# Last quarter of the channel mixer ordered by tile of positions, on six more weight tiles, with single sums of squares at the seam and the end

## What was changed

In the last quarter ff1 and ff2 alternate by tile of positions: ff1 of tile t + 1, the norm of tile t - 1, ff2 of tile t. Since all eight weight tiles of the quarter are then in use at once, six of them get places of their own in the region CR (`at_place`), two stay in `wsl`. From the second quarter on ff1's float32 intermediate is `T`, not `Tf`. The norms at the seam (four tiles) and at the end (three of the four tiles) no longer add squares in pairs, and at the end no chunk goes to GpSimd. The scheduler's cost model gets a higher transfer rate with another latency, and a charge on VectorE while GpSimd computes.

```diff
@@ -144,6 +144,7 @@
         ready = [0.0] * len(ops)
         free = {e: 0.0 for e in ENGS}
         bus = 0.0
+        pooling_until = 0.0
         later = {e: [] for e in ENGS}
         can = {e: [] for e in ENGS}
         table = None
@@ -175,10 +176,14 @@
             if e == "act" and sets[op.tab] is not None and table not in sets[op.tab]:
                 cost += 1300
                 table = sets[op.tab][0]
+            if e == "dve" and pooling_until > now:
+                cost += min(cost, pooling_until - now)
             free[e] = now + cost
+            if e == "pool" and not op.dma and cost > 300:
+                pooling_until = now + cost
             if op.dma:
-                bus = max(bus, now + cost) + op.nbytes / 190.0
-                done = bus + 2000
+                bus = max(bus, now + cost) + op.nbytes / 260.0
+                done = max(bus + 1500, now + cost + 4000)
             else:
                 done = now + cost + op.lat
             streams[e].append(i)
@@ -1130,19 +1135,45 @@
             Tf = RR([place("Tf", [128, 512], F32, CR + 2048 * i) for i in range(4)])
             hid = place("hid", [128, 8, S], BF16, MR)
             last = l + 1 == n_layers
+            def at_place(name, at, src):
+                w = place(name, [128, 8, 256], BF16, at)
+                dma("pool", w[:, :, :].ap, src.rearrange("(kc p) n -> p kc n", p=128), [w[:, :, :]], [], 1048576)
+                return w
+
             for fg in range(4):
-                w1s = [] if fg else [Wts(full(w_ff1[l, :, q * 256:q * 256 + 256])) for q in range(4)]
-                for q, jj, t in ([(q, jj, t) for q in range(4) for jj, t in TORD] if fg else
-                                 [(q, jj, t) for t in range(NTT) for q in range(4) for jj in range(2)]):
-                    if True:
-                        if len(w1s) == q:
-                            w1s.append(Wts(full(w_ff1[l, :, fg * 1024 + q * 256:fg * 1024 + q * 256 + 256])))
-                        b = banks() if fg or t + 1 == NTT else bk7()
-                        proj(w1s[q], jj * 128, lambda dc: Asl(dc, t), b)
-                        t_ = Tf()
-                        act(t_[:, :], ps[:, b, :], AF.Relu)
-                        tt(hid[:, 2 * q + jj, t * TT:(t + 1) * TT], t_[:, :], t_[:, :], ALU.mult)
-                w2 = [Wts(full(w_ff2[l, fg * 1024:(fg + 1) * 1024, q * 256:q * 256 + 256])) for q in range(4)]
+                w1s = []
+
+                if fg == 3:
+                    w1s = [Wts(full(w_ff1[l, :, fg * 1024 + q * 256:fg * 1024 + q * 256 + 256])) for q in range(2)]
+                    w1s += [at_place("w1", CR + 8192 + 4096 * q, w_ff1[l, :, fg * 1024 + 512 + q * 256:fg * 1024 + 768 + q * 256])
+                            for q in range(2)]
+                    w2 = [at_place("w2", CR + 16384 + 4096 * q, w_ff2[l, fg * 1024:, q * 256:q * 256 + 256]) for q in range(4)]
+
+                def ff1(q, jj, t, bk):
+                    if len(w1s) == q:
+                        w1s.append(Wts(full(w_ff1[l, :, fg * 1024 + q * 256:fg * 1024 + q * 256 + 256])))
+                    b = bk()
+                    proj(w1s[q], jj * 128, lambda dc: Asl(dc, t), b)
+                    t_ = Tf() if fg == 0 else T()
+                    act(t_[:, :], ps[:, b, :], AF.Relu)
+                    tt(hid[:, 2 * q + jj, t * TT:(t + 1) * TT], t_[:, :], t_[:, :], ALU.mult)
+
+                def ff1_tile(t, bk=banks):
+                    for q in range(4):
+                        for jj in range(2):
+                            ff1(q, jj, t, bk)
+
+                if fg == 0:
+                    for t in range(NTT):
+                        ff1_tile(t, bk7 if t + 1 < NTT else banks)
+                elif fg < 3:
+                    for q in range(4):
+                        for jj, t in TORD:
+                            ff1(q, jj, t, banks)
+                if fg < 3:
+                    w2 = [Wts(full(w_ff2[l, fg * 1024:(fg + 1) * 1024, q * 256:q * 256 + 256])) for q in range(4)]
+                else:
+                    ff1_tile(0)
 
                 def ff2(j, t, c0=0, w=TT):
                     b = banks()
@@ -1161,19 +1192,23 @@
                     if not last:
                         for dc in range(8):
                             dma("sp", xs_t[dc, :, t * TT:(t + 1) * TT], xsl(dc, t).ap, [xsv(dc, t)], [xsl(dc, t)], 262144)
-                        norm_x(t, vb + VPL)
+                        norm_tile(lambda dc: xsl(dc, t), vb + VPL, lambda dc: Asl(dc, t))
                         return
                     part = lambda dc: xt[t][:, dc, c0:c0 + w]
-                    norm_tile(part, VPL * DEPTH, part, tw=w, aside=(1, 4, 6) if t >= 2 else (), pair=PAIR if t < 3 else ())
+                    norm_tile(part, VPL * DEPTH, part, tw=w, )
                     for dc in range(8):
                         dma("sp", outT[dc, :, t * TT + c0:t * TT + c0 + w], part(dc).ap, [], [part(dc)], 512 * w)
 
                 todo = None
                 for t in range(NTT):
                     for c0, w in (((0, 256), (256, 128), (384, 128)) if last and t + 1 == NTT else ((0, TT),)):
+                        if t + 1 < NTT:
+                            ff1_tile(t + 1)
+                        if todo is not None and not c0:
+                            after(*todo)
                         for j in range(8):
                             ff2(j, t, c0, w)
-                        if todo is not None:
+                        if c0:
                             after(*todo)
                         todo = (t, c0, w)
                 after(*todo)
```

## The computation

```python
def rmsnorm(x, g):
    xf = x.astype(jnp.float32)
    y = xf * lax.rsqrt(jnp.mean(xf * xf, axis=-1, keepdims=True) + EPS)
    return (y * g.astype(jnp.float32)).astype(x.dtype)

for l in range(DEPTH):
    # token mixers (pooling, forgetting attention, spatial gating), gates, memory cross-attention
    ...
    # squared-ReLU channel mixer
    hf = rmsnorm(x, norm_ffn_g[l])
    x = x + jnp.square(jax.nn.relu(hf @ w_ff1[l])) @ w_ff2[l]
return rmsnorm(x, final_norm_g)
```

## Baseline

| | |
|---|---|
| time, median of 3 | 2374.82 us (2372.71 to 2376.72) |
| profiled execution: time, span of the slowest core | 2377.74 us, 2376.2 us |
| busy: PE / DVE / ACT / POOL | 96% / 50% / 40% / 13% |
| chain that ended last | PE 90%, DVE 3%, ACT 3%, issue 2%, POOL 1% |

### Profiler output for the unedited kernel

One profiled execution on the slowest core, in us unless ns is written; L12 is line 12 of the kernel. 1 busy time (PEld: TensorE's weight loads), 2 busy tenths in 40 slices (PEclk: granted clock), 3 DMA queues, 4 the chain that ended last, 5 costly groups with the idle time before them and its releaser, 6 DMA issues.

```text
span 2376.2 us, 38028 instructions; the slowest of 8 cores (2368.2 to 2376.2 us)
## 1 busy us (share of the span) xinstructions
PE 2291.1 (96%) x13956; PEld 1142.7 (48%) x13956; DVE 1178.5 (50%) x1831; ACT 960.1 (40%) x1472; POOL 305.3 (13%) x310
## 2 busy tenths in 40 slices
PE   5899999999999999999999999999999999999996
PEld 1465654444444444444446656444444444444444
DVE  4446544444546634343584664544444564434347
ACT  4677662233544312112357868332354430302133
POOL 4200310001101200000130031000011000000002
PEclk8899999999999999999999999999999999999998
DMA  7321582224420232232352028333252013322304
GB/s 174 64 29 20 90 134 36 36 36 76 67 28 1 36 45 36 36 41 40 99 124 30 11 44 121 79 49 48 45 89 36 1 17 49 42 36 37 44 1 142
DMA packets 170292, 128.86 MB, mean 54 GB/s; under 512 B 6912, under 2 KB 143488, under 8 KB 170112
## 3 DMA queue, kind: packets, MB, share of 16 engines
q0 software_dynamic: 139680, 80.92, 26.6%
q1 hardware_dynamic: 30432, 45.51, 6.6%
HBM read 190.14 MB, written 16.78 MB: 87 GB/s over the span
## 4 chain that ended last, share of the span: by engine, by line
PE 90%; DVE 3%; ACT 3%; issue 2%; POOL 1%; DMA 0%; ACTq 0%; SPq 0%; DVEq 0%; POOLq 0%
PE ps L485 90%; ACT pb L436 1%; DVE A L449 1%; DVE sq L442 1%; POOL sB L442 0%; DVE x L449 0%; DVE dT L449 0%; DMA x<-xT 0%; DVE hm L449 0%; DVE kT L461 0%; ACT T L436 0%; ACT sq L436 0%; ACT P L436 0%; POOL sA L442 0%; DVE sA L442 0%
## 5 line engine op out<-in xcount | busy, mean ns | idle before, releaser
L485 PE MATMUL ps<-A,wsl 128*128 128x512 bf16 x3840 | 852.3, 380 | 1.2 <-DVE qT L456 1.2
L485 PEld LDWEIGHTS ps<-A,wsl 128*128 128x128 bf16 x3840 | 374.0, 98 | 447.3 <-issue 4.1
L485 PE MATMUL ps<-hid,wsl 128*128 128x512 bf16 (+2 forms) x2176 | 448.0, 368 | 5.3 <-DVE x L442 5.3
L436 ACT ACTIVATE Tf<-ps 128x512 f32<-128x512 f32 x256 | 151.9, 598 | 599.5 <-PE ps L485 591.4
L442 DVE TENSOR_TENSOR x<-ps,x 128x512 f32<-128x512 f32 (+2 forms) x336 | 220.6, 664 | 289.0 <-PE ps L485 288.7
L485 PEld LDWEIGHTS ps<-hid,wsl 128*128 128x128 bf16 x2176 | 209.9, 99 | 240.7 <-issue 5.5
L436 ACT ACTIVATE pb<-ps 128x1024 bf16<-128x1024 f32 (+1 forms) x320 | 276.0, 895 | 57.7 <-PE ps L485 55.9
L442 DVE TENSOR_TENSOR hid<-Tf 128x512 bf16<-128x512 f32 x256 | 175.0, 691 | 232.3 <-ACT Tf L436 232.3
L449 DVE SCALAR_TENSOR_TENSOR T<-T,ps 128x512 f32<-128x512 f32 x160 | 106.9, 686 | 264.3 <-PE ps L485 203.5
L436 ACT ACTIVATE T<-ps,halfb 128x512 f32<-128x512 f32 x128 | 87.9, 687 | 244.9 <-PE ps L485 241.8
L436 ACT ACTIVATE T<-x 128x512 f32<-128x512 f32 x152 | 89.6, 628 | 153.2 <-DVE sq L442 74.4
(11 more groups left out here) (135 smaller groups left out, 2167.1 us busy)
## 6 DMA issues: line engine op xcount, KB each, us to landing
wsl<-w_ff POOLq DMA_DIRECT2D x64, 512.0 KB, 5.9
x<-xT SPq DMA_DIRECT2D x64, 256.0 KB
wsl<-w_in POOLq DMA_DIRECT2D x30, 512.0 KB, 9.2
wsl<-w_xkv POOLq DMA_DIRECT2D x16, 512.0 KB, 11.8
xsave<-x SPq DMA_DIRECT2D x32, 256.0 KB
x<-xsave SPq DMA_DIRECT2D x32, 256.0 KB
wsq<-w_qkv POOLq DMA_DIRECT2D x24, 256.0 KB, 6.5
outT<-x SPq DMA_DIRECT2D x24, 256.0 KB
```

The costliest lines, as they stand in the source:

```text
L436: P.add("act", [lambda h: h.activation(out=o, in_=i_, func=func, scale=sc, bias=bi)], [out], [in_] + more, 175 + 0.833 * size(out) + 90 * ...
L485: fns.append(lambda h, o=o, l_=l_, r_=r_, start=start, stop=stop, kw=kw: h.matmul(o, lhsT=l_, rhs=r_, start=start, stop=stop, **kw))
```

## Expected

TensorE was taken to bound the kernel where the change acts, VectorE the tail. Terms -7.5 + 1.7 - 1.5 + 3.4 = -3.9 us, with perhaps 1 us more gain from freer weight slots, gave 2370 us, range 2363 to 2379.

## On the chip

New time over old: 0.996, so close to no change.

The kernel with the change took 2365.37 us (median of 6 runs) against 2376.06 us before (6 runs): a ratio of 0.996, interval 0.9948 to 0.9972. Two of the runs before (2776.54 and 2816.25 us) and one after (2595.93 us) were slow ones; the ratio is that of the others, whose medians are 2375.11 and 2365.24 us, 9.9 us apart. In the profiled execution the slowest core's span fell from 2376.2 to 2363.5 us, and the cores drew apart: 2368.2 to 2376.2 us before, 2347.9 to 2363.5 us after.

The account below looks back on a forecast made before the run.

Parts of the forecast that it names:

- the sum: Whole kernel: -7.5 us in the tail, +1.7 and +3.4 for added matmuls, -1.5 of seam idle time, giving -3.9 us.
- the strongest way to a slower kernel: Attention stages reordered by changed scheduler costs, next layer's q and k tiles waiting: 2382 us at 12 us; slower 0.15.
- the feared waits: Reordered attention stages, and q and k tiles waiting for the last ff2: 12 us of new waits would give 2382 us.
- the tail behind the third tile's ff2: End of the kernel, from about 2335 us, bound by VectorE: about 7.5 us shorter.
- the sum matmuls ahead of it: End: added sum-of-squares matmuls at 0.214 us cost 2.6 us, 0.9 falling into idle time; 1.7 in the total.
- the final-norm multiplies: Tail on VectorE: 13 at 1.122 us, 13.7 us, become eight at 0.686 us, 5.5 us: 8.2 us less.
- pair sums: Tail: three leave VectorE, about 2 us saved at 0.686 us each.
- chunks come back: Tail: the last parts' nine chunks return from GpSimd to VectorE, adding 2.9 us.
- idle time back: Seam of the layers: 1.5 us regained of TensorE's 2.57 us of idle time.
- added matmuls: Seam of the layers: more sum-of-squares matmuls, as norms make 8 instead of 4, at 0.214 us each, cost 3.4 us.
- The next layer's q and k tiles: Behind the seam: lying on the new weight tiles, they wait for the last ff2, part of a 12 us risk.

## Afterwards

### Why the prediction was right on the end and missed the start

The forecast was 2370 us with 2363 to 2379 as its range, a gain of some 4 to 5 us; the kernel took 2365.37 us against 2376.06, ratio 0.996 (0.9948 to 0.9972). That this lies inside the range is owed to the range's width: the larger part of the gain comes from a place to which the sum gave no term. The main cause is not the channel mixer but the scheduler's new costs. The change also alters the costs by which the scheduler orders the whole program (a higher transfer rate with another latency, and a charge on VectorE while GpSimd computes), and that alone, with nothing else changed, brings the first softmax exponential forward from 90.5 to 81.2 us (medians of the cores). In the changed kernel it is 80.6 us: 9.9 of the 14.8 us by which the median core's span fell. With the old costs put back the changed kernel starts attention at 91.0 us again, and of 14.8 us only 3.1 are left. Ahead of attention TensorE runs the same matmuls in both kernels and idles 25.9 us instead of 35.6 (medians).

**The step that failed.** The prediction named the new costs only as a risk, the strongest way to a slower kernel, through attention stages put in another order. It gave them no term in the sum and looked at no row of the first 100 us. There TensorE waited 14.5 us for normed tiles, against 2.57 us of idle time at the seam. With the new costs the sums of squares of the fourth tile run ahead of the third tile's projections, not behind them; the fourth tile's rstd, on which its projections wait, is done at 59.5 in place of 75.4 us. It takes both new costs: the transfer lines alone leave the first exponential at 90.7 us, the charge alone at 90.8. Why the scheduler turns the order round only with both was not followed. From the first exponential to the last quarter of layer 2 the changed kernel takes as long as before, 2143.3 us, so the feared waits did not come, in sum.

**Part of the start is given back.** Attention's first matmul moved forward by 13.2 us (89.6 to 76.4, medians), its exponential by 9.9. On ScalarE the square of the memory tile now stands ahead of the exponential, where before it stood behind it, and on most cores it waits for a load. ScalarE's timeline in the changed kernel, slowest core:

```profile
84.34 0.42 ACT L441 ACTIVATE sq<-mT 128x256 bf16<-128x256 f32 x1 [5.39 <-DMA mT<-memT]
84.78 0.64 ACT L441 ACTIVATE ps<-ps,negbf 8x512 f32<-8x512 f32 x1
85.37 1.69 ACT L441 ACTIVATE pb<-ps 128x1024 bf16<-128x1024 f32 x2
```

and the fastest core, where the load had landed:

```profile
74.72 0.42 ACT L441 ACTIVATE sq<-mT 128x256 bf16<-128x256 f32 x1
75.16 0.64 ACT L441 ACTIVATE ps<-ps,negbf 8x512 f32<-8x512 f32 x1
75.74 1.69 ACT L441 ACTIVATE pb<-ps 128x1024 bf16<-128x1024 f32 x2
```

The cores draw apart: attention's first matmul starts at 73.5 to 79.0 us by core (88.0 to 90.2 before), and with this wait the first exponential at 75.7 to 85.4 us (88.8 to 91.0 before). The metric is the slowest core, which in the profiled execution gains 12.7 us and not the median core's 14.8; over the runs of the result the time fell by 9.9 us.

The traces show what goes with this parting of the cores. GpSimd's second multiply in the third tile's norm, slowest and fastest core:

```profile
56.32 5.59 POOL L447 TENSOR_TENSOR A<-T,rstd 128x512 bf16<-128x512 f32 x1 [0.49 <-POOL A L447]
```

```profile
51.77 1.27 POOL L447 TENSOR_TENSOR A<-T,rstd 128x512 bf16<-128x512 f32 x1 [0.48 <-POOL A L447]
```

It takes 5.1 to 5.6 us on four cores, beside VectorE's multiplies of the same norm, and 1.3 us on the other four. Behind it GpSimd clears parts of the k tiles, on these SyncE's transfers into k wait (up to 8.2 us at a time on the slowest core, 3.4 on the fastest), and the six later loads of the memory tile stand behind those in SyncE's queue: issued from 80.0 us on the slowest core, from 70.5 on the fastest. By the profile, the square of the memory tile waits 5.0 to 5.7 us for its load on the four cores with the long multiply and 0 to 2.0 us on the others. In all four kernels here with both new costs, those that start early, the long multiply (16 of 32 cores) goes with a wait of 5.0 to 7.3 us, the short one with 0 to 3.5. No run takes the long multiply away, so its price in the time is not shown.

**The end: right size, wrong credit.** The prediction put the tail behind the third tile's ff2 at 7.5 us less, and the sum matmuls ahead of it at 1.7 us more. Measured (medians): the tail up to the last write of x went from 34.1 to 25.5 us, 8.6 less, and the way from the last quarter's first square to it from 95.4 to 97.6 us, 2.2 more. The last stores took 1.6 us more (6.7 to 8.3), a term that the sum lacked and that was not traced to its cause; together 4.8 us. The slowest cores' tails, before and after (start:end, then PE, PEld, DVE, ACT, POOL, granted clock, DMA, GB/s):

```profile
2334.72:2369.49 34.77, 23.27 (x225) 18.51 (x222) 29.01 (x56) 18.31 (x52) 13.34 (x14) 0.78 0.48 165
```

```profile
2329.11:2354.57 25.46, 19.61 (x224) 16.28 (x222) 20.20 (x57) 12.02 (x37) 0.00 (x0) 0.96 0.40 130
```

The prediction called the tail bound by VectorE, and credited a good part of the gain to the final-norm multiplies speeding up from 1.122 to 0.686 us without GpSimd: 3.5 us for eight, with 2 us of pair sums gone and 2.9 us of chunks come back, 2.6 us in all. VectorE's work did shrink by about that: with pair sums and GpSimd's slices put back the multiplies take 1.183 us in place of 0.744, and VectorE is busy 23.0 us of the tail in place of 20.2 (medians). But the tail is then 26.3 us, only 0.8 more: VectorE idles 3.3 us of it in place of 5.3. With GpSimd away but all ff1 ahead of ff2, two tiles' multiplies still lie in the tail and it is 31.6 us, 1.4 more than beside GpSimd. So of 2.8 us less work on VectorE only 0.8 became time with the order by tile, and none without it. (These runs exchange multiplies, chunks and sums together; the faster multiplies alone were not tried.) The order by tile, which moves the second tile's norm out of the tail, makes the difference: with the new costs it takes the tail from 30.2 to 26.3 us beside GpSimd, and from 31.6 to 25.5 us without. Nor is it free: it lengthens the way ahead of the tail from 95.0 to 96.5 us and from 95.9 to 97.6 us, so that 2.4 and 4.4 us remain. Here the prediction miscounted. It put 8 more sum matmuls ahead of the tail, 1.7 us; the trace has 17 in place of 5 from the last quarter's first square to the third tile's last ff2 matmul, since all eight of the second tile's sums come forward, and 12 at 0.214 us are 2.6 us. The new costs alone take 0.3 us off this way (95.4 to 95.0), which leaves the 2.2 measured.

A term that the sum lacked lies in TensorE itself. It idles 11.8 us of the tail before and 5.8 after; the other 2.6 us of the tail's 8.6 are busy time, 22.3 and 19.7 us for about the same number of matmuls (225 and 224 above), at a mean granted clock of 0.77 to 0.83 by core before and 0.91 to 0.97 after. That the clock makes this difference fits the rows and was not tried by itself.

The kernel with pairs and slices put back ends 1.9 us sooner behind the last quarter's first square (129.5 against 131.4 us), 1.6 of it in the last stores. The new costs alone shorten the tail as well (34.1 to 30.2 us), and they do so through the charge on VectorE beside GpSimd (30.2 us with that charge alone); the gains of the costs and of the order overlap and do not add.

The slowdown itself is as a rule has it: the Trainium skill's page "SBUF — State Buffer", section "Who interferes with whom", says that a VectorE instruction with two SBUF inputs contends with a GpSimd instruction that reads SBUF. The traces agree, with 1.122 us beside GpSimd and 0.744 us without it; what they add is that this price was not what set the end.

**The seam: near the forecast, by another way.** The prediction gave 1.5 us of idle time back for 3.4 us of added matmuls, 1.9 us more. Measured: the stretch from the last quarter's first square of layer 1 to the second layer's first exponential went from 146.5 to 146.0 us, the first 40 exponentials behind it from 48.4 to 49.9 us, 1.0 us more; over both, TensorE idles 1.6 us in place of 3.4. But the added matmuls hardly lengthen it: with the pair sums put back, and so 16 matmuls fewer, it is only 0.3 us shorter, and TensorE idles 4.6 us. They fill time in which TensorE would wait. The new costs alone make this stretch 2.9 us longer, the change with the old costs 0.2. The next layer's q and k tiles, which lie on the new weight tiles, brought no wait that shows: TensorE waits there for exponentials (0.8 us on the slowest core) and for no load. So of the sum, -3.9 us, the end and the seam gave -4.8 and +1.0; that this agrees so closely is in part luck, since the tail gave 1.1 us more than forecast, the seam cost 0.9 less, and the sums ahead of the tail (0.5 more) and the last stores (1.6) took that back.

### What to carry to other kernels

Where a change touches the costs of a scheduler that orders the whole program, read the waits of the whole program first, and price the stretch where the bounding engine waits most, however far it lies from the change. Before crediting a faster instruction at the end of a kernel, ask which work is still in the tail: moving one tile's norm out of it was worth 4 to 6 us of the tail (2.4 to 4.4 us net of TensorE's time ahead of it), while new norms with multiplies a third faster gave 0.8 us with that order and cost 1.4 without. A gain at the start counts only as far as the slowest core gets it: here a GpSimd multiply of 5 us on half of the cores went with a late load there.

### What the runs showed of the hardware

The same multiplies on VectorE and GpSimd cost the one engine or the other 2 to 4 us. Both kernels run six VectorE multiplies and two GpSimd multiplies of the second tile's norm side by side, with starts less than 0.1 us apart. Before, VectorE and GpSimd (start, length, what, idle before):

```profile
38.89 6.19 DVE L449 SCALAR_TENSOR_TENSOR A<-x,vecs,rstd 128x512 bf16<-128x512 f32 x6 [4.84 <-ACT rstd L436]
```

```profile
38.94 2.94 POOL L442 TENSOR_TENSOR A<-T,rstd 128x512 bf16<-128x512 f32 x2 [7.47 <-ACT rstd L436]
```

After:

```profile
39.26 4.04 DVE L454 SCALAR_TENSOR_TENSOR A<-x,vecs,rstd 128x512 bf16<-128x512 f32 x6
```

```profile
39.17 6.67 POOL L447 TENSOR_TENSOR A<-T,rstd 128x512 bf16<-128x512 f32 x2 [8.18 <-ACT rstd L441]
```

Before, VectorE pays (6.19 us for its six, against 4.04 after); after, GpSimd pays (6.67 us for its two, against 2.94 before), and it is so on all eight cores of each. The loss has two shapes. GpSimd's first multiply takes 5.26 us and its second 1.26: the first lasts about as long as VectorE's whole run of six and one multiply of its own. VectorE's first two take 1.86 and 1.76 us, one beside each multiply of GpSimd, and the other four 0.74.

The Trainium skill's page "SBUF — State Buffer", section "SBUF: two separate sides", says that the one that starts first has the shared ports for its whole instruction and the other blocks until it is done. These rows do not show it so: by their starts VectorE was first before (38.89 against 38.94 us) and GpSimd after (39.17 against 39.26 us), and each lost. The third tile's norm in the kernel before is as the page has it, with GpSimd 0.37 us ahead and VectorE paying (1.45 us for its first multiply):

```profile
55.78 2.93 POOL L442 TENSOR_TENSOR A<-T,rstd 128x512 bf16<-128x512 f32 x2 [5.75 <-ACT rstd L436]
```

```profile
56.15 1.45 DVE L449 SCALAR_TENSOR_TENSOR A<-x,vecs,rstd 128x512 bf16<-128x512 f32 x1 [0.54 <-ACT rstd L436]
```

Starts on GpSimd are rough in a profile, so which engine wins when both start within 0.1 us stays open. That the same pair of runs can cost either engine 2 to 4 us is what the rows show.
